# A decoder layer on eight cores: feed-forward weights loaded two blocks per transfer, in rows of 16 KB

**Profiler page.** The page is one execution under the profiler, slowest core; times in us unless marked ns, Lnnn a source line. Parts: engine busy times, 40 slices in busy tenths (PEclk is TensorE's granted clock), DMA queues, the critical chain, the costliest instruction groups (busy, mean ns, idle before and its releaser), DMA issues.

```text
span 962.0 us, 10775 instructions; the slowest of 8 cores (957.1 to 962.0 us)
## 1 busy us (share of the span) xinstructions
PE 852.4 (89%) x3838; PEld 564.8 (59%) x3838; DVE 846.7 (88%) x1086; ACT 582.3 (61%) x843; POOL 11.4 (1%) x7
## 2 busy tenths in 40 slices
PE   4858889998998799979999799989987999989987
PEld 1546667785565477868875455555544555545543
DVE  5799898999799899988889799888889988878898
ACT  2311212644544555647677599787776877978784
POOL 0000000000000000000000000000004000000000
PEclk9977778789998989999999899999989999989998
DMA  8999999999999999999999999999999999999993
GB/s 271 340 336 333 341 335 337 340 341 338 342 341 328 312 334 322 330 341 340 331 330 348 342 330 342 337 344 331 343 336 340 334 344 339 343 336 337 346 322 129
DMA packets 46781, 317.09 MB, mean 330 GB/s; under 512 B 5285, under 2 KB 5607, under 8 KB 10244
## 3 DMA queue, kind: packets, MB, share of 16 engines
q1 hardware_dynamic: 45506, 311.32, 95.4%
q10 hardware_dynamic: 1223, 5.11, 1.7%
HBM read 315.62 MB, written 0.52 MB: 329 GB/s over the span
## 4 chain that ended last, share of the span: by engine, by line
DMA 42%; DVE 37%; PE 12%; ACT 5%; issue 3%; SPq 0%; ACTq 0%; DVEq 0%
DMA ring<-w_stream 37%; DVE wL L883 14%; PE ps L1190 12%; DVE ring L891 10%; DMA ring<-w_ada_t 6%; DVE wLmore L883 4%; ACT wH L609 3%; DVE tmp L933 1%; DVE uL L938 1%; ACT u2f L826 1%; DVE wsum L1035 0%; DVE zL L1069 0%; DVE yc L1167 0%; DVE yc L1173 0%; DVE kA L988 0%
## 5 line engine op out<-in xcount | busy, mean ns | idle before, releaser
L883 DVE TENSOR_TENSOR wL<-ring,wH 128x1024 fp32r<-128x1024 f32 (+1 forms) x230 | 268.6, 1210 | 52.3 <-ACT wH L609 51.7
L609 ACT ACTIVATE wH<-ring 128x1024 fp32r<-128x1024 f32 (+1 forms) x230 | 231.2, 1045 | 117.0 <-DMA ring<-w_stream 101.6
L891 DVE CUSTOM_DVE_ANT_0 ring<-ring,csil 128x2048 f32<-128x2048 f32 x96 | 218.0, 2284 | 15.7 <-ACT csil L600 9.2
L1190 PE MATMUL ps<-uH,wH 128*128 128x512 f32 x208 | 94.7, 455 | 36.9 <-DVE uL L938 22.6
L883 DVE TENSOR_TENSOR wLmore<-ring,wHmore 128x1024 fp32r<-128x1024 f32 x68 | 85.2, 1298 | 10.9 <-ACT wHmore L609 10.9
L1190 PE MATMUL ps<-uH,wL 128*128 128x512 f32 x208 | 92.9, 447 | 0.0
L1190 PE MATMUL ps<-uL,wH 128*128 128x512 f32 x208 | 92.7, 446 | 0.0
L883 DVE TENSOR_TENSOR wLmore<-more,wHmore 128x1024 fp32r<-128x1024 f32 x64 | 75.0, 1216 | 7.6 <-ACT wHmore L609 7.5
L1190 PE MATMUL ps<-wHmore,u2H 128*66 128x512 f32 x176 | 73.3, 416 | 5.4 <-DVE wLmore L883 5.4
L609 ACT ACTIVATE wHmore<-ring 128x1024 fp32r<-128x1024 f32 x68 | 68.8, 1059 | 15.2 <-DMA ring<-w_stream 13.7
L1190 PEld LDWEIGHTS ps<-uH,wH 128*128 128x128 f32 x208 | 45.1, 217 | 55.7 <-issue 30.9
(11 more groups left out here) (230 smaller groups left out, 1493.9 us busy)
## 6 DMA issues: line engine op xcount, KB each, us to landing
ring<-w_stream SPq DMA_DIRECT2D x137, 1024.0 KB, 15.1
ring<-w_ada_t SPq DMA_DIRECT2D x96, 1024.0 KB, 11.9
more<-w_stream SPq DMA_DIRECT2D x48, 1024.0 KB, 21.1
ring<-w_first SPq DMA_DIRECT2D x8, 912.0 KB, 11.8
xk<-x_t SPq DMA_DIRECT2D x16, 256.0 KB, 12.1
xn<-x_nat ACTq DMA_DIRECT2D x4, 1024.0 KB, 11.5
ring<-w_stream SPq DMA_DIRECT2D x8, 512.0 KB, 20.1
out<-outf SPq DMA_DIRECT2D x2, 256.0 KB, 2.0
```

The costliest lines, as they stand in the source:

```text
L609: A_(split_half(i)[0][:, 0:size], raw, ACT.Copy).then_inc(S["w_hi"], 1)
L883: V.tensor_tensor(lo[:, 0:size], raw, hi[:, 0:size].bitcast(F32), ALU.subtract)\
L891: V.tensor_tensor_reduce(out=slot[:], in0=slot[:], in1=csil[:], scale=1.0, scalar=0.0, op0=ALU.mult, op1=ALU.add, accum_out=mod[:, i:i + 1])\
L1190: return nc.tensor.matmul(out_, lhsT, rhs, start=first, stop=last, skip_group_check=True)
```

**Timings so far.**

| | before |
|---|---|
| median of 3 runs | 963.51 us |
| profiled execution, its slowest core | 962.0 us |
| TensorE busy | 852.4 us (89%) |
| VectorE busy | 846.7 us (88%) |
| ScalarE busy | 582.3 us (61%) |
| moved by DMA | 317.09 MB, mean 330 GB/s |
| high parts on ScalarE, L609, mean of one half | 1.05 us |
| low parts on VectorE, L883, mean of one half | 1.21 us |
| w_stream to a ring slot, issue to landing, median | 15.1 us |
| w_stream to a `more` slot, issue to landing, median | 21.1 us |

**Reference program.**

```python
mod = silu(c) @ w_ada + b_ada                  # 2048 x 12288: six vectors
sh1, sc1, g1, sh2, sc2, g2 = split(mod, 6)
u = x * (1 + sc1) + sh1                        # x: 512 x 2048, float32
y = token_mixer(u, ...)                        # w_in, gated linear attention, dilated attention, w_out
x = layer_norm(ALPHA * x + (1 + g1) * y)
u = x * (1 + sc2) + sh2
h = u @ w_up                                   # 2048 x 11264
a, g = split(causal_depthwise_conv3(h), 2)
y = (silu(g) * a) @ w_down                     # 5632 x 2048
x = layer_norm(ALPHA * x + (1 + g2) * y)
```

**Change tried.** From the feed-forward weights on, up to the last four blocks, two blocks that follow each other are stored side by side in memory and fetched by one transfer of 2 MB into two neighbouring slots, in rows of 16 KB instead of 8 KB. The pair signals one semaphore, and its issue waits until both slots are free. For this the slots are laid out anew: csil moves behind the five ring slots and becomes the sixth slot once the last w_ada block has been multiplied (from block 145 on, by the kernel's own order); from block 163 on there are eight slots, in four pairs. Before, the sixth, seventh and eighth slot all came with the feed-forward stage.

```diff
--- before.py
+++ after.py
@@ -309,19 +309,37 @@
 BLOCKS = stream_blocks()
 RING_BLOCKS = [b for b in BLOCKS if b[0] != "x"]
 BLOCK_AT = {b: n for n, b in enumerate(RING_BLOCKS)}
-FFN_BLOCK = BLOCK_AT["w", FIRST_HALF["ua", 0] // 2]
+LAST_ADA = max(n for n, b in enumerate(RING_BLOCKS) if b[0] == "ada")
+SIX_FROM = -(-(LAST_ADA + 1) // RING) * RING
+EIGHT_FROM = SIX_FROM + 3 * (RING + 1)
+assert EIGHT_FROM >= BLOCK_AT["w", FIRST_HALF["ua", 0] // 2] and (len(RING_BLOCKS) - LATE - EIGHT_FROM) % 2 == 0
+
+
+def paired(n):
+
+    return EIGHT_FROM <= n < len(RING_BLOCKS) - LATE
+
+
+def pair_head(n):
+
+    return n - (n - EIGHT_FROM) % 2 if paired(n) else n
 
 
 def ring_slots():
 
-    late = [(FFN_BLOCK + i) % RING for i in range(RING)] + list(range(RING, RING + MORE))
     slots, before, count, last, seen = [], [], [], {}, {}
     for n in range(len(RING_BLOCKS)):
-        s = n % RING if n < FFN_BLOCK else late[(n - FFN_BLOCK) % (RING + MORE)]
+        if n < SIX_FROM:
+            s = n % RING
+        elif n < EIGHT_FROM:
+            s = (n - SIX_FROM) % (RING + 1)
+        else:
+            s = (n - EIGHT_FROM) % (RING + MORE)
         slots.append(s)
         before.append(last.get(s))
-        seen[s] = seen.get(s, 0) + 1
-        count.append(seen[s])
+        head = slots[pair_head(n)]
+        seen[head] = seen.get(head, 0) + (pair_head(n) == n)
+        count.append(seen[head])
         last[s] = n
     return slots, before, count
 
@@ -359,9 +377,10 @@
         return nc.alloc_sbuf_tensor_at(name, shape, dt, offset=at)
 
     ring = [sb(f"ring{s}", [P, SLOT], F32) for s in range(RING)]
+    ring_at = used[0] - RING * SLOT * 4
+    csil = sb("csil", [P, D], F32)
     wH = [sb(f"wH{s}", [P, HALF], F32R) for s in range(W_RING)]
     wL = [sb(f"wL{s}", [P, HALF], F32R) for s in range(W_RING)]
-    csil = sb("csil", [P, D], F32)
     vecs = sb("vecs", [P, NVEC], F32)
     mod = sb("mod", [P, 96], F32)
     lnA = sb("lnA", [P, 2, KT], F32)
@@ -476,7 +495,10 @@
     landed = [nc.alloc_semaphore(f"ring{s}_in") for s in range(RING + MORE)]
     wH += [over(f"wHmore{s}", [P, HALF], F32R, kb) for s, kb in enumerate((128, 24, 56, 64))]
     wL += [over(f"wLmore{s}", [P, HALF], F32R, kb + 4) for s, kb in enumerate((128, 24, 56, 64))]
-    ring += [over(f"more{s}", [P, SLOT], F32, 8 * s) for s in range(MORE)]
+    ring += [sb("more0", [P, SLOT], F32, at=ring_at + RING * SLOT * 4)]
+    ring += [over(f"more{s}", [P, SLOT], F32, 8 * s - 8) for s in range(1, MORE)]
+    duo = [sb(f"duo{s}", [P, 2 * SLOT], F32, at=ring_at + 2 * s * SLOT * 4) for s in range(3)]
+    duo += [over("duo3", [P, 2 * SLOT], F32, 0)]
 
     def bank(b, rows=P, cols=T):
         return ps[0:rows, b, 0:cols]
@@ -487,7 +509,10 @@
             return w_ada_t[i][:, 0:SLOT], SLOT
         if i < KT // 2:
             return w_first[i], 2 * FIRST_W
-        return w_stream[i - KT // 2][:, 0:SLOT], SLOT
+        if paired(BLOCK_AT[item]):
+            return w_pairs[(BLOCK_AT[item] - EIGHT_FROM) // 2][:, 0:2 * SLOT], 2 * SLOT
+        i -= KT // 2 + (sum(map(paired, range(len(RING_BLOCKS)))) if BLOCK_AT[item] > EIGHT_FROM else 0)
+        return w_stream[i][:, 0:SLOT], SLOT
 
     def freed(item):
 
@@ -501,7 +526,7 @@
 
     def block_ready(item):
         n = BLOCK_AT[item]
-        return landed[SLOTS[n]], 16 * SLOT_COUNT[n]
+        return landed[SLOTS[pair_head(n)]], 16 * SLOT_COUNT[n]
 
     def half_ready(h):
 
@@ -510,7 +535,10 @@
 
     def raw_half(h):
 
-        slot = ring[SLOTS[BLOCK_AT["w", h // 2]]]
+        n = BLOCK_AT["w", h // 2]
+        slot = ring[SLOTS[n]]
+        if paired(n):
+            slot = duo[SLOTS[n] // 2][:, SLOTS[n] % 2 * SLOT:(SLOTS[n] % 2 + 1) * SLOT]
         size = FIRST_W if HALVES[h][0] == "first" else HALF
         return slot[:, h % 2 * size:(h % 2 + 1) * size], size
 
@@ -550,12 +578,19 @@
                     sp.dma_start(xk[:, k % X_RING, :], x_t[k]).then_inc(x_in[k % X_RING], 16)
                     continue
                 n = BLOCK_AT[item]
-                if BEFORE[n] is not None:
-                    sp.wait_ge(*freed(RING_BLOCKS[BEFORE[n]]))
-                elif SLOTS[n] >= RING:
+                if pair_head(n) != n:
+                    continue
+                last = n + 1 if paired(n) else n
+                if BEFORE[last] is not None:
+                    sp.wait_ge(*freed(RING_BLOCKS[BEFORE[last]]))
+                elif SLOTS[n] == RING:
+                    sp.wait_ge(S["ada_dot"], len(ADA_ORDER))
+                elif SLOTS[n] > RING:
                     sp.wait_ge(S["y_step"], 8)
                 source, size = block_source(item)
-                if n < len(RING_BLOCKS) - LATE:
+                if paired(n):
+                    sp.dma_start(duo[SLOTS[n] // 2][:], source).then_inc(landed[SLOTS[n]], 16)
+                elif n < len(RING_BLOCKS) - LATE:
                     sp.dma_start(ring[SLOTS[n]][:, 0:size], source).then_inc(landed[SLOTS[n]], 16)
                 else:
 
@@ -1579,7 +1614,13 @@
         part = unit(what, i)[:, start:start + n]
         w_stream[at:at + n // 2] = part.reshape(P, n // 2, 2, HALF).transpose(1, 0, 2, 3)
         at += n // 2
-    w_stream = spaced(w_stream.reshape(-1, P, SLOT))
+    w_stream = w_stream.reshape(-1, P, SLOT)
+    count = len(RING_BLOCKS) - LATE - EIGHT_FROM
+    start = len(w_stream) - LATE - count
+    w_pairs = np.zeros((count // 2, P, 2 * SLOT + PITCH - SLOT), f32)
+    w_pairs[:, :, 0:2 * SLOT] = w_stream[start:start + count].reshape(-1, 2, P, SLOT).transpose(0, 2, 1, 3)\
+        .reshape(-1, P, 2 * SLOT)
+    w_stream = spaced(np.concatenate([w_stream[:start], w_stream[start + count:]]))
 
     w_ada_t = spaced(w_ada[0].T.reshape(6 * KT, P, D))
     w_gate = np.concatenate([np.asarray(w_gla_gate)[0], np.asarray(b_gla_gate)[0][None]])
```

More of the change, by code:

```diff
@@ L346, with build @@
 ADA_RANK = {i: r for r, i in enumerate(ADA_ORDER)}
-def build(nc, x_t, x_nat, c_in, pos_rows, w_first, w_stream, w_ada_t, w_gate, vec, tok_rows, span_win,
+def build(nc, x_t, x_nat, c_in, pos_rows, w_first, w_stream, w_pairs, w_ada_t, w_gate, vec, tok_rows, span_win,
           win_mask, band_bias, eye, ln_sel, ln_rows, gnorm_rows, out):
@@ L1613 @@
     shared = {"c_in": np.ascontiguousarray(np.asarray(c).reshape(1, D)), "w_first": w_first, "w_stream": w_stream,
+              "w_pairs": w_pairs,
               "w_ada_t": w_ada_t, "w_gate": w_gate, "eye": eye, "ln_sel": ln_sel,
@@ L1627 @@
             "vec": own_vec, **own_constants, **shared})
-    order = ("x_t x_nat c_in pos_rows w_first w_stream w_ada_t w_gate vec tok_rows span_win win_mask "
+    order = ("x_t x_nat c_in pos_rows w_first w_stream w_pairs w_ada_t w_gate vec tok_rows span_win win_mask "
              "band_bias eye ln_sel ln_rows gnorm_rows").split()
```

**Predicted.** The prediction took the kernel to be bound by its weight stream. Minus 4.7 us for rate plus 2.4 us for late landing gave about minus 2.3 us, or 961.2 us, 8 times in 10 between 954.0 and 967.0 us.

**Outcome.** Slower: a run takes 1.0% more time than it did.

| | before | after |
|---|---|---|
| median | 963.58 us (962.65 to 964.32) | 975.43 us (970.28 to 997.19) |
| ratio to before, 95% interval | | 1.0103 (1.0081 to 1.0126) |
| profiled execution, slowest core | 962.0 us | 969.9 us |

The highest of the changed kernel's times comes from a disturbed run; such runs are in the medians, and in no ratio and no mean over cores of this document. By the ratio the change costs 9.9 us (0.0103 x 963.58). The forecast was 961.2 us, with a range of 954.0 to 967.0.

The account below looks back on a forecast made before the run.

Parts of the forecast that it names:

- Slots are no limit.: Weight ring: a block queues 21.4 of 24.9 us; a pair frees its slot 3 to 4 us later, leaving over 15 us queued.
- The zero for the sixth slot: Before the feed-forward weights: the stream there already runs without gaps worth a microsecond, so the sixth slot gains zero.
- A rate 1.2% higher, minus 4.7 us: Feed-forward weight stream, 389 us at 340 GB/s: 16 KB rows gain 1.2%, estimated between none and 7%, minus 4.7 us.
- Plus 2.4 us for the late landing at the end: Kernel's end: a pair's first block lands 3.1 us later; two more halves waiting for VectorE cost two splits, 2.36 us.
- The sum: Whole kernel: minus 4.7 for rate, plus 2.4 for late landing, about minus 2.3 us, giving 961.2 us.
- The rival named: Weight stream: memory itself is the shared limit, long rows bring no rate, lumpy landings alone act; 966 us, no separate chance.
- a shared limit sets the steady rate: Steady weight stream: engines reached 366 GB/s with short rows, so something shared, not the engines, limits the rate near 341.

**Why the prediction was wrong.**

**The main cause of the loss is the order in which the slots are refilled at the start of the feed-forward stage.** The change gives the two slots that become empty before the layer norm (6 and 7) to the fourth pair, behind the third, which needs slots 4 and 5, and slot 5 holds a block that is split only after the layer norm. SyncE issues in order, so the stream stood still between 540 and 560 us on every core, for 6.8 us on average (6.2 to 7.0). With the order altered so that the empty slots come first, and all pairs kept, the kernel took 964.3 us (ratio 1.0006 to before, 0.9997 to 1.0016), and the gap shrank to 1.2 us. In two measurements the changed kernel's ratio was 1.0103 and 1.0101.

- **"Slots are no limit."** This step failed: the refilling of the slots was put at nothing, and its cost was the gap of 6.8 us. It was argued from the steady state, in which a block waits 21.4 of 24.9 us in the queue and a pair's later release does no harm. That held: from 600 to 900 us the DMA share is 1.00 in both kernels. But the slots are there for the one place where VectorE stops splitting, the layer norm from 542 to 556 us, and the number that counts is how many blocks can be issued before it ends: up to block 169 before, up to 166 after. The new order of slots was in the diff and wasn't followed over this place. With single blocks the same order still cost 4.1 us (968.05 against 963.95 us): one of the three blocks is lost to the pairing of two slots (it came back as the last one issued went from 166 to 167), the rest to the order. The zero for the sixth slot did hold: with single blocks and the altered order it is all that is left of the change, and the kernel took 963.95 us (ratio 0.9998).
- **A rate 1.2% higher, minus 4.7 us.** The mechanism was right and the term somewhat too large. From 600 to 900 us the rate is 342.4 GB/s after and 339.8 before, 0.8%, or 3.0 us of 389. It is the rows that bring it: with the same transfers of 2 MB in rows of 8 KB, and the altered order in both, the rate was 339.4 GB/s against 342.6, and the time 968.66 us against 964.3, 4.4 us more (4.1 us by the mean of the cores). Its size rested on little: an upper bound from 366 GB/s in one stretch of 4 us near the end, and 301 in the one ahead of it. In the steady stream of that core such stretches, all with rows of 8 KB, already range from 313 to 354 GB/s (600 to 640 us), and in the one with 366 three of the other cores had a DMA share of only 0.70 to 0.78.
- **Plus 2.4 us for the late landing at the end.** The place was on the path: the chains of waits of all eight cores in the changed kernel go back to the landing of the pair before the last, 33.6 to 33.7 us before their ends, where before one did (33.9 us) and the others went back to landings 13.0 to 27.6 us before. As a price it missed. On the slowest core 8.8 us lie between that landing and TensorE's closing run, before and after, so the two further splits that the 2.4 us stood for lengthened nothing there. Splitting up the last two pairs left a ratio of 1.0019 against 1.0006, so it won nothing that can be measured; in five of eight cores TensorE's own work then stood at the end of the chain. And transfers of 2 MB in rows of 8 KB took 4.7 us more than single blocks, with the altered order in both (968.66 against 963.95 us; 3.8 us by the mean of the cores). Part of that is there long before the end: from 560 to 600 us their mean rate was 327.9 GB/s against 338.2, 1.2 us (40 x 0.03). What the rest is stays open.
- **The sum.** Without the slot order it came to nothing: ratio 1.0006, or 0.4 us under before by the mean of the cores, where minus 2.3 was forecast. The rows gave 4.1 us and the transfers of 2 MB took 3.8, where 4.7 and 2.4 were put down. The rival named, that the long rows bring no rate and the lumpy landings act alone for 966 us, was not what happened, since the rate did come; the kernel with pairs in rows of 8 KB and the altered order is that rival built, and took 968.66 us.

The prediction's reading that a shared limit sets the steady rate stands untested. The Trainium skill's page "DMA: Bandwidth & Descriptors", in its section on bandwidth, gives about 358 GB/s to each of two cores that stream from one memory stack at once; the traces here have 340 with rows of 8 KB and 342 to 344 with rows of 16 KB, 4 to 5% under it.

The same page, in the section on the anatomy of one DMA, written for transfers that GpSimd issues, says of the DMA engines in general that they wait on no semaphore and that any such wait is served on the issuing sequencer before dispatch. By that rule, and with SyncE issuing in order, a transfer whose slot is empty can't pass one whose slot is full. The trace agrees: nothing was issued by SyncE from 540.18 to 558.12 us, while in the kernel before the same memory was in use from 544.03 us.

**What to carry to other kernels.**

When a ring of buffers grows in mid-stream and transfers are issued in order, list for the longest pause of the consumer which blocks can be issued before it ends; an empty buffer behind a full one counts for nothing. A stream that is 99% busy on average hides exactly the places that its buffers were bought for, so follow a new slot order over each of them by block number. And price a larger transfer and a longer row apart: here the one cost about 4 us and the other gave about 4 us.

**What the runs showed of the hardware.**

With all eight cores streaming, from 600 to 900 us, rows of 16 KB ran at 342.6 GB/s per core against 339.4 for rows of 8 KB in transfers of the same 2 MB. Transfers of 2 MB were no faster than those of 1 MB with the same rows (339.4 against 340.0 GB/s). And a stream that is ahead need not end the kernel sooner: from 930 to 950 us the kernel with pairs, rows of 16 KB and the altered order had 3.6 MB left to move and the one with single blocks 4.25 MB (mean rate over the cores times 20 us), so its stream was some 1.9 us ahead at 340 GB/s. Yet its core mean is only 0.3 us lower. Its last weight packets trail, too: they came at 945.6 us on the mean of the cores against 945.8 us with single blocks.
